# A limit on the gathers under way: Pool waits for the third one ahead to land

## The chip, the cores and the metric

The kernel runs on all eight cores of one Trainium2 chip. Each core runs the same program; layer 0 is computed in full by each of them, and of the last layer each returns its own 64 of the 512 tokens. The metric is the device time in microseconds (us) of the slowest core.

## What is computed

A decoder trunk of two residual layers over 512 tokens of width 1024, all in float32. Layer 0 is an attention layer, layer 1 a recurrent one; behind each stands a retrieval layer ("PEER"). The change lies in the retrieval layer of layer 0:

```python
def peer_ffn(h, w_q, sub_keys, u_tab, v_tab):
    ...
    q = jnp.einsum('bsd,de->bse', h, w_q)...reshape(B, S, PEER_HEADS, 2, PEER_HALF)
    s = jnp.einsum('bshcd,hckd->bshck', q, sub_keys)
    top_s, top_i = lax.top_k(s, K)
    ...
    ids = i1 * PEER_NKEYS + i2
    g = jax.nn.softmax(best_s, axis=-1)
    ...
        act = jax.nn.gelu(jnp.einsum('btd,bthkd->bthk', xb, u_tab[idb]), approximate=False)
        w = (gb * act)
        return jnp.einsum('bthk,bthkd->btd', w, v_tab[idb])
```

For each token, 8 heads pick 16 of 128 x 128 = 16384 experts each. An expert is a row of `u_tab` and a row of `v_tab`, 1024 numbers each: the token's product with the u row goes through a gelu, is weighed with the gate, and scales the v row that is added to the result.

## The kernel before

The retrieval layer of layer 0 (`peer`) has three stages of its own: the pick stage (`peer_pick`) finds the experts and gates, the gate stage (`peer_gates`) turns them into a dense matrix of gates, and the dense stage (`peer_dense`) computes the experts. It splits the 512 tokens in two kinds:

- 384 tokens are computed densely: all 16384 experts, 128 at a time, in 128 dense stages s. PE makes the products with 128 rows of u (`U`, 24 matmuls of 384 columns) and, after gelu and gates, the products with 128 rows of v (`V`, 18 matmuls of 512 columns). Each float32 operand is split in a high and a low part: ACT makes `v_hi`, `w_hi` and `u_hi`, DVE makes `w_lo` and `u_lo`, Pool makes `v_lo` (L2279). All of these are double-buffered. The u products of the first 74 dense stages (AHEAD) are made in the pick and gate stages and stored, so that dense stages 0 to 73 have `V` alone on PE, and load stored activations in place of u.
- 128 tokens (one per partition) are computed by gathering: 128 picks each, for which a u row and a v row are fetched by an indirect DMA (L1434), 256 gathers in all. One gather fetches one row for each of the 128 partitions. This is the class `Gather`. The rows land in a ring of 9 slots; DVE uses them in the fixed order `order` (L1455: u row times token, summed into `dots`; L1467: v row times weight, added into an accumulator), with the picks in batches of 16: two batches of u first, then v and u batches in turn.

Two semaphores control a gather n: `used` counts the rows that DVE has used, and Pool issues gather n once `used` has reached n - 8, which frees its slot; `landed[n % 9]` rises by 16 when the gather has landed, and DVE waits for it ahead of the use.

When are the gathers issued and used? In the gate stage 24 of them (0 to 23), spread evenly; Pool has no other work there. In the dense stage `per_stage` gives the rows that DVE uses in each dense stage: none in stages 0 to 3, one in each of 4 to 73, 162 in the 50 stages from 74 to 123 (three or four each), none in the last four. `first_row[s]` is the first row of stage s. Pool's loop is

```python
            split_v(0)
            for s in range(NK):
                if s + 1 < NK:
                    split_v(s + 1)

                for _ in range(ISSUES if s < FIRST_ROWS else 2 * ISSUES):
                    if issued < min(G.N, first_row[s] + G.SLOTS):
                        G.issue(pool, issued)
                        issued += 1
```

with ISSUES = 3 and FIRST_ROWS = 4: it splits v for the stage after, then issues gathers as far as the ring goes. DVE does in stage s, in this order: `u_lo`, the gates times activations for stage s + 1 (`w`, L2311), the rows of stage s, and `w_lo` of stage s + 1 (L2317). SP loads v (a pair of blocks when both blocks of the pair before the last have been split, L2176), the gate block of four stages (`g`, L2163), the stored activations, and from stage 74 on u (L2159). SP's loads and Pool's gathers are in two queues that the same 16 DMA engines serve.

The retrieval layer of layer 1 (`own_layer`) uses the same class with 28 slots. In it Pool already waits, for gathers 4 to 27, until the gather four ahead has landed (FLIGHT = 4). That loop is not changed.

Of the kernel before, what the change touches and what calls it, by code (L numbers as in the profile page):

```python
# [55 lines left out]
class Core:  # L56


    def __init__(self, nc, ctx, A):
        self.nc, self.A = nc, A  # L60
        self.sems = []
        self.out_stored = nc.alloc_semaphore(name="out_stored")
        self.h = ctx.enter_context(nc.sbuf_tensor("h", [P, TT, D], F32))
        self.ident = ctx.enter_context(nc.sbuf_tensor("ident", [P, P], F32))
        self.ps = [ctx.enter_context(nc.psum_tensor(f"bank{i}", [P, 512], F32)) for i in range(8)]
# [1338 lines left out]
class Gather:  # L1404
# [5 lines left out]

    B = 16

    def __init__(self, c, name, picks, u_tab, v_tab, rows, ids, gates, base, slots, acc, dots, act, w):

        self.u_tab, self.v_tab, self.rows, self.ids, self.gates = u_tab, v_tab, rows, ids, gates
        self.SLOTS, self.ring = len(slots), slots
        self.base, self.acc, self.dots, self.act, self.w = base, acc, dots, act, w
        self.landed = [c.sem(f"{name}_landed{i}") for i in range(self.SLOTS)]
        self.used, self.gelu, self.weighted = (c.sem(f"{name}_{s}") for s in ("used", "gelu", "weighted"))
        self.picks, self.tiles = picks, rows.shape[1]  # L1420
        B, batches = self.B, self.tiles * picks // self.B
        self.order = [("u", k) for k in range(2 * B)]
        for b in range(batches):
            self.order += [("v", k) for k in range(b * B, (b + 1) * B)]
            if b + 2 < batches:
                self.order += [("u", k) for k in range((b + 2) * B, (b + 3) * B)]
        self.at = {step: n for n, step in enumerate(self.order)}
        self.batches, self.N = batches, len(self.order)

    def issue(self, pool, n):  # L1430
        side, k = self.order[n]
        if n >= self.SLOTS:
            pool.wait_ge(self.used, n - self.SLOTS + 1)
        pool.indirect_dma_start(self.ring[n % self.SLOTS], None, self.u_tab if side == "u" else self.v_tab,  # L1434
                                bass.IndirectOffsetOnAxis(ap=self.ids[:, k:k + 1], axis=0)) \
            .then_inc(self.landed[n % self.SLOTS], 16)
# [904 lines left out]
def peer(c, A):  # L2341

    nc, name = c.nc, "peer0"
    Gm = nc.dram_tensor("gate_matrix", (P, NK // ROWS, STAGES, ROWS, STAGE), F32).ap()
    acts = nc.dram_tensor("acts_ahead", (AHEAD // 2, P, 2, TD), F32).ap()
    ROWS_USED = 24
    with ExitStack() as st:
        def sb(n, shape, dt=F32):
            return st.enter_context(nc.sbuf_tensor(f"{name}_{n}", shape, dt))
        hi, lo = sb("hn_hi", [P, KD, SEQ], F32R), sb("hn_lo", [P, KD, SEQ], F32R)  # L2350
        rows = sb("rows", [P, NG, D])
        ids, row_gates = sb("ids", [P, NG * PH * TOPK], U32), sb("row_gates", [P, NG * PH * TOPK])
        acts_stored = [c.sem(f"{name}_acts_stored{i}") for i in range(3)]
        picks, gates = ([sb(f"{n}{i}", [P, TD], F16) for i in range(2)] for n in ("picks", "gates"))
        iota = sb("iota", [P, NK, 2], F16)
        with ExitStack() as st3:
            W = PickInputs(c, name, st3, A)
            norm_block(c, f"{name}_norm", A["ffn_norm_g0"], hi, lo, W.first_loads, rows)
            peer_pick(c, f"{name}_pick", hi, lo, W, acts, acts_stored, picks, gates, iota, ids, row_gates)
        ring = sb("gather_ring", [P, 9, D])  # L2360
        acc = [[sb(f"gather_acc{t}_{i}", [P, D]) for i in range(2)] for t in range(NG)]
        dots, gather_act, gather_w = (sb(f"gather_{n}", [P, NG * PH * TOPK]) for n in ("dots", "act", "w"))
        G = Gather(c, f"{name}_gather", PH * TOPK, A["peer_u0"], A["peer_v0"], rows, ids, row_gates, c.h,
                   [ring[:, i, :] for i in range(ring.shape[1])], acc, dots, gather_act, gather_w)

        gate_acts = sb("gate_acts", [P, 2, 2, TD])
        gate_acts_stored = [c.sem(f"{name}_gate_acts_stored{i}") for i in range(2)]
        peer_gates(c, f"{name}_gate", hi, lo, A, acts, picks, gates, iota, Gm, G, ROWS_USED, gate_acts,
                   gate_acts_stored)
        peer_dense(c, f"{name}_dense", hi, lo, A, Gm, acts, G, ROWS_USED, gate_acts, gate_acts_stored)  # L2370
# [416 lines left out]
def build(nc, A, out):  # L2787
    with ExitStack() as ctx:
        c = Core(nc, ctx, A)
        c.make_recurrent(ctx)  # L2790
        constants(c, A)
        even_layer(c, A)
        c.end_layer()
        peer(c, A)
        c.end_layer()
        c.make_own(ctx)
        odd_layer(c, A, out)
        c.end_layer()
# [39 lines left out]
```

## Time and profile before

| | us |
|---|---|
| time of the kernel, median of 3 runs | 2307.84 |
| the three runs | 2244.6, 2322.51, 2307.84 |
| time of the profiled execution | 2251.17 |
| its span on the slowest core (core 1) | 2249.5 |
| spans of the eight cores | 2214.4 to 2249.5 |
| PE busy in the span | 1803.4 (80%) |
| DVE busy | 1637.1 (73%) |
| ACT busy | 760.9 (34%) |
| Pool busy | 1175.8 (52%) |

The span is the time from the first to the last instruction of a core; the profiled execution's own time is 1.7 us more. All times of rows are counted from the start of the span of core 1. The gate stage lies at about 760 to 980 us, the dense stage at about 980 to 1830 us. The DMA engines moved 476.10 MB in the span, of which 201.88 MB are gathers.

### The profile page before, as it was taken

To read this page: it belongs to the slowest core of one execution; us is meant where nothing else is said; L and a number is where in the kernel's file an instruction comes from. 1 tells how busy PE (TensorE), PEld (TensorE's weight loads), DVE (VectorE), ACT (ScalarE), POOL (GpSimd) and SP (SyncE) were. 2 spreads that over 40 slices of the span, in tenths; PEclk is the share of its full clock that TensorE was granted. 3 is DMA by queue.
4 is the path that set the end of the run, shared out by engine and by line. 5 is a ranking of instruction groups with operands and counts; after the bars stand their busy time and mean duration, and the time that the engine had idled before them with its cause. 6 is when DMAs were issued, how large, how long until landed. Compare 5 with 4: busy or idle time off the path is not lost. (4 is left out here: it accounts for less than half of the span.)

```text
span 2249.5 us, 25740 instructions; the slowest of 8 cores (2214.4 to 2249.5 us)
## 1 busy us (share of the span) xinstructions
PE 1803.4 (80%) x9053; PEld 1498.0 (67%) x9053; DVE 1637.1 (73%) x2857; ACT 760.9 (34%) x1258; POOL 1175.8 (52%) x764
## 2 busy tenths in 40 slices
PE   5897998889999888969999989999999979781000
PEld 4685555679999777867777779888888866540000
DVE  3533555527999598928989979898988865858778
ACT  4143555333333343522333333333333336630000
POOL 2433533244545411037778767777877725516861
PEclk9897999999999999979999999999999989895555
DMA  6331001254434599989899998999999917549996
GB/s 110 69 70 35 1 1 27 70 158 133 137 105 128 178 289 270 278 262 316 299 313 312 310 300 282 329 323 325 323 330 327 319 45 213 149 155 326 322 321 207
DMA packets 253183, 476.10 MB, mean 212 GB/s; under 512 B 33344, under 2 KB 152640, under 8 KB 253056
## 3 DMA queue, kind: packets, MB, share of 16 engines
q1 hardware_dynamic: 197616, 272.58, 40.1%
q0 software_dynamic: 55440, 201.88, 27.7%
q8 instruction: 73, 1.20, 0.2%
q14 instruction: 54, 0.44, 0.1%
HBM read 432.34 MB, written 42.07 MB: 211 GB/s over the span
## 5 line engine op out<-in xcount | busy, mean ns | idle before, releaser
L2279 POOL TENSOR_TENSOR peer_dense_v_lo<-peer_dense_v,peer_dense_v_hi 128x1024 fp32r<-128x1024 f32 x128 | 335.1, 2618 | 265.0 <-ACT peer_dense_v_hi L2240 263.7
L2214 PE MATMUL bank<-peer_dense_v_hi,peer_dense_w_hi 128*128 128x512 f32 x768 | 312.5, 407 | 65.8 <-DVE peer_dense_w_lo L2317 60.9
L2215 PE MATMUL bank<-peer_dense_v_lo,peer_dense_w_hi 128*128 128x512 f32 x768 | 304.9, 397 | 0.0
L2216 PE MATMUL bank<-peer_dense_v_hi,peer_dense_w_lo 128*128 128x512 f32 x768 | 304.5, 397 | 0.0
L2317 DVE TENSOR_TENSOR peer_dense_w_lo<-peer_dense_w,peer_dense_w_hi 128x384 fp32r<-128x384 f32 x128 | 229.9, 1796 | 57.9 <-ACT peer_dense_w_hi L2246 56.3
L2240 ACT ACTIVATE peer_dense_v_hi<-peer_dense_v 128x1024 fp32r<-128x1024 f32 x128 | 135.8, 1061 | 321.1 <-PE bank L2216 249.3
L2214 PEld LDWEIGHTS bank<-peer_dense_v_hi,peer_dense_w_hi 128*128 128x128 f32 x768 | 146.9, 191 | 125.4 <-issue 90.0
L1434 POOL DMA_INDIRECT peer_gather_ring<-in_peer_u,peer_ids x128 | 150.2, 1174 | 131.6 <-DVE peer_gather_dots L1455 95.2
L1467 DVE SCALAR_TENSOR_TENSOR peer_gather_acc<-peer_gather_ring,peer_gather_w,peer_gather_acc 128x1024 f32<-128x1024 f32 x126 | 195.4, 1576 | 25.4 <-DMA peer_gather_ring<-in_peer_v,peer_ids 20.9
L1455 DVE CUSTOM_DVE_ANT_0 peer_gather_ring<-peer_gather_ring,peer_rows 128x1024 f32<-128x1024 f32 x128 | 179.8, 1418 | 29.1 <-DMA peer_gather_ring<-in_peer_u,peer_ids 28.6
L1638 PE MATMUL bank<-peer_hn_hi,peer_pick_w_hi 128*128 128x384 f32 (+1 forms) x496 | 176.1, 355 | 11.3 <-POOL peer_pick_w_lo L1744 7.0
L1434 POOL DMA_INDIRECT peer_gather_ring<-in_peer_v,peer_ids x128 | 161.3, 1260 | 26.7 <-issue 21.5
L1639 PE MATMUL bank<-peer_hn_lo,peer_pick_w_hi 128*128 128x384 f32 (+1 forms) x496 | 174.7, 352 | 0.0
L1640 PE MATMUL bank<-peer_hn_hi,peer_pick_w_lo 128*128 128x384 f32 (+1 forms) x496 | 174.5, 352 | 0.0
L2216 PEld LDWEIGHTS bank<-peer_dense_v_hi,peer_dense_w_lo 128*128 128x128 f32 x768 | 147.4, 192 | 32.6
L1744 POOL TENSOR_TENSOR peer_pick_w_lo<-peer_u,peer_pick_w_hi 128x1024 fp32r<-128x1024 f32 x46 | 113.1, 2463 | 104.8 <-ACT peer_pick_w_hi L1687 104.8
L2215 PEld LDWEIGHTS bank<-peer_dense_v_lo,peer_dense_w_hi 128*128 128x128 f32 x768 | 147.4, 192 | 27.8
L2203 PE MATMUL bank<-peer_hn_hi,peer_dense_u_lo 128*128 128x384 f32 x432 | 145.1, 336 | 0.0
L2201 PE MATMUL bank<-peer_hn_hi,peer_dense_u_hi 128*128 128x384 f32 x432 | 144.9, 335 | 0.0
L2202 PE MATMUL bank<-peer_hn_lo,peer_dense_u_hi 128*128 128x384 f32 x432 | 144.7, 335 | 0.0
L2246 ACT ACTIVATE peer_dense_w_hi<-peer_dense_w 128x384 fp32r<-128x384 f32 x128 | 66.0, 515 | 216.5 <-DVE peer_dense_w L2311 207.3
L1638 PEld LDWEIGHTS bank<-peer_hn_hi,peer_pick_w_hi 128*128 128x128 f32 x496 | 94.3, 190 | 17.0 <-issue 7.2
(464 smaller groups left out, 4422.9 us busy)
## 6 DMA issues: line engine op xcount, KB each, us to landing
peer_dense_v<-in_peer_v SPq DMA_DIRECT2D x64, 1024.0 KB
peer_dense_u<-in_peer_uT SPq DMA_DIRECT2D x27, 1024.0 KB
gate_matrix<-peer_gate_stage SPq DMA_DIRECT2D x12, 2048.0 KB, 19.7
peer_dense_g<-gate_matrix SPq DMA_DIRECT2D x32, 768.0 KB
peer_u<-in_peer_uT SPq DMA_DIRECT2D x23, 1024.0 KB, 6.3
peer_gate_u<-in_peer_uT SPq DMA_DIRECT2D x14, 1024.0 KB
even_w_in<-in_even_w_in SPq DMA_DIRECT2D x22, 512.0 KB, 5.1
lru_w_in<-in_odd_w_in SPq DMA_DIRECT2D x20, 512.0 KB, 6.0
```

Of the source, the lines that this page charges most:

```text
L1434: pool.indirect_dma_start(self.ring[n % self.SLOTS], None, self.u_tab if side == "u" else self.v_tab, bass.IndirectOffsetOnAxis(ap=self.id ...
L1455: dve.tensor_tensor_reduce(row, row, self.rows[:, k // self.picks, :], 1.0, 0.0, ALU.mult, ALU.add, self.dots[:, k:k + 1]) \
L1467: dve.scalar_tensor_tensor(acc[:], row, w, acc[:], ALU.mult, ALU.add).then_inc(self.used, 1)
L1638: pe.matmul(o, wh, hi[:, k, tokens], start=(k == 0), stop=False)
L1639: pe.matmul(o, wh, lo[:, k, tokens], start=False, stop=False)
L1640: last = pe.matmul(o, wl, hi[:, k, tokens], start=False, stop=(k == KD - 1))
L2203: last = pe.matmul(o, ul, hi[:, k, tokens], start=False, stop=(k == KD - 1))
L2214: pe.matmul(o[:], wh, vh, start=(x == 0), stop=False)
L2215: pe.matmul(o[:], wh, vl, start=False, stop=False)
L2216: last = pe.matmul(o[:], wl, vh, start=False, stop=(x == NK - 1))
L2279: pool.tensor_tensor(v_lo[:, x % 2], v[:, x // 2 % 2, x % 2], v_hi[:, x % 2].bitcast(F32), ALU.subtract).then_inc(S["v_lo"], 1)
L2317: dve.tensor_tensor(w_lo[:, x % 2], w[:, x % 2], w_hi[:, x % 2].bitcast(F32), ALU.subtract).then_inc(S["w_lo"], 1)
```

## The change

`Gather` gets an argument `flight`. With it, Pool waits ahead of gather n, for n of 3 and above, until gather n - 3 has landed. The gate and dense stages pass 3; the gathers of layer 1 are as before. The order of all instructions, the ring and the loops are the same.

```diff
-    def __init__(self, c, name, picks, u_tab, v_tab, rows, ids, gates, base, slots, acc, dots, act, w):
+    def __init__(self, c, name, picks, u_tab, v_tab, rows, ids, gates, base, slots, acc, dots, act, w, flight=None):
...
-        self.picks, self.tiles = picks, rows.shape[1]
+        self.picks, self.tiles, self.flight = picks, rows.shape[1], flight
...
         if n >= self.SLOTS:
             pool.wait_ge(self.used, n - self.SLOTS + 1)
+        if self.flight and n >= self.flight:
+            m = n - self.flight
+            pool.wait_ge(self.landed[m % self.SLOTS], 16 * (m // self.SLOTS + 1))
         pool.indirect_dma_start(self.ring[n % self.SLOTS], None, self.u_tab if side == "u" else self.v_tab,
...
-                   [ring[:, i, :] for i in range(ring.shape[1])], acc, dots, gather_act, gather_w)
+                   [ring[:, i, :] for i in range(ring.shape[1])], acc, dots, gather_act, gather_w, flight=3)
```

## Rows read from the trace of the kernel before

**Rows 1.** The span in 40 equal slices of 56 us; DMA in tenths.

```profile
DMA  6331001254434599989899998999999917549996
GB/s 110 69 70 35 1 1 27 70 158 133 137 105 128 178 289 270 278 262 316 299 313 312 310 300 282 329 323 325 323 330 327 319 45 213 149 155 326 322 321 207
```

**Rows 2.** Busy time by stretch, with PE clock, DMA share and GB/s.

```profile
1200.00:1300.00 100.00, 94.05 (x383) 71.95 (x383) 90.64 (x70) 32.30 (x45) 78.20 (x44) 0.97 0.95 314
1600.00:1700.00 100.00, 92.17 (x460) 81.93 (x459) 87.50 (x92) 32.51 (x46) 76.51 (x48) 1.00 0.99 327
```

**Rows 3.** DMA issues with the size of each.

```profile
peer_dense_v<-in_peer_v SPq DMA_DIRECT2D x64, 1024.0 KB
peer_dense_u<-in_peer_uT SPq DMA_DIRECT2D x27, 1024.0 KB
...
peer_dense_g<-gate_matrix SPq DMA_DIRECT2D x32, 768.0 KB
```

**Rows 4.** Timeline of SP's queue, two v loads 19 pairs apart.

```profile
1409.81 0.37 SPq L2176 DMA_DIRECT2D peer_dense_v<-in_peer_v  x1
...
1753.95 0.37 SPq L2176 DMA_DIRECT2D peer_dense_v<-in_peer_v  x1
```

**Rows 5.** Waits from 1370 to 1830 us: total us, times, longest us.

```profile
POOL peer_dense_v_lo L2279 <- ACT peer_dense_v_hi L2240: 81.6, 41, 6.2
...
DVE peer_gather_ring L1455 <- DMA peer_gather_ring<-in_peer_u,peer_ids: 28.6, 18, 2.6
PE bank L2214 <- DVE peer_dense_w_lo L2317: 25.9, 25, 2.1
...
DVE peer_gather_acc L1467 <- DMA peer_gather_ring<-in_peer_v,peer_ids: 20.9, 17, 2.9
...
ACT peer_dense_v_hi L2240 <- DMA peer_dense_v<-in_peer_v: 1.1, 1, 1.1
```

**Rows 6.** Timeline of Pool: gathers 183 and 189, start and duration.

```profile
1587.54 1.33 POOL L1434 DMA_INDIRECT peer_gather_ring<-in_peer_u,peer_ids  x1 [0.27 <-issue]
...
1602.30 0.94 POOL L1434 DMA_INDIRECT peer_gather_ring<-in_peer_u,peer_ids  x1 [0.27 <-issue]
```

**Rows 7.** Timeline of DVE: first uses of rows 183 and 193.

```profile
1603.69 3.05 DVE L1455 CUSTOM_DVE_ANT_0 peer_gather_ring<-peer_gather_ring,peer_rows 128x1024 f32<-128x1024 f32 x1 [1.32 <-DMA peer_gather_ring<-in_peer_u,peer_ids]
...
1631.75 2.30 DVE L1467 SCALAR_TENSOR_TENSOR peer_gather_acc<-peer_gather_ring,peer_gather_w,peer_gather_acc 128x1024 f32<-128x1024 f32 x1 [2.51 <-DMA peer_gather_ring<-in_peer_v,peer_ids]
```

**Rows 8.** Timelines of Pool and PE: a split of v and its product.

```profile
1612.94 3.18 POOL L2279 TENSOR_TENSOR peer_dense_v_lo<-peer_dense_v,peer_dense_v_hi 128x1024 fp32r<-128x1024 f32 x1 [2.16 <-ACT peer_dense_v_hi L2240]
...
1624.57 0.47 PE L2214 MATMUL bank<-peer_dense_v_hi,peer_dense_w_hi 128*128 128x512 f32 x1 [0.38 <-DVE peer_dense_w_lo L2317]
```

**Rows 9.** Timeline of Pool in layer 1: first and fifth gather.

```profile
2016.83 1.00 POOL L1434 DMA_INDIRECT own_room_a<-in_peer_u,own_a_ids  x1 [22.75 <-DVE own_a_ids L2709]
...
2022.24 0.94 POOL L1434 DMA_INDIRECT own_room_a<-in_peer_u,own_a_ids  x1 [0.80 <-DMA own_room_a<-in_peer_u,own_a_ids]
```

**Rows 10.** Timeline of Pool: gathers 24, 27, 32, 33 and 98.

```profile
996.04 1.10 POOL L1434 DMA_INDIRECT peer_gather_ring<-in_peer_u,peer_ids  x1 [0.16 <-issue]
...
1003.14 1.11 POOL L1434 DMA_INDIRECT peer_gather_ring<-in_peer_u,peer_ids  x1
...
1012.76 0.94 POOL L1434 DMA_INDIRECT peer_gather_ring<-in_peer_v,peer_ids  x1 [0.27 <-issue]
...
1025.91 1.10 POOL L1434 DMA_INDIRECT peer_gather_ring<-in_peer_v,peer_ids  x1
...
1328.73 1.10 POOL L1434 DMA_INDIRECT peer_gather_ring<-in_peer_v,peer_ids  x1
```

**Rows 11.** Waits from 1000 to 1370 us.

```profile
ACT peer_dense_v_hi L2240 <- DMA peer_dense_v<-in_peer_v: 49.4, 11, 5.8
...
PE bank L2214 <- DVE peer_dense_w_lo L2317: 19.3, 13, 4.0
```

**Rows 12.** Waits from 760 to 1000 us.

```profile
POOL peer_gather_ring L1434 <- DVE peer_gather_dots L1455: 95.2, 15, 8.3
```

## The prediction

> **What bounds the kernel now.** The strip of the span in 40 slices comes first: the DMA engines are full from the gate stage to the end of the dense stage, at some 300 to 330 GB/s [rows 1]. The table by stretches then parts the dense stage in two. In its first part (stages 0 to 73, about 980 to 1370 us) PE is busy 94% and DMA 95%; in its second (from stage 74, about 1370 to 1810 us) DMA stands at 0.99 and 327 GB/s while PE is busy 92% [rows 2]. I call the second the full part: per stage it loads two 512 KB weight blocks (v and u, each loaded as a 1024 KB pair), a quarter of a 768 KB gate block, and 162/50 = 3.24 gathered rows of 128 x 1024 x 4 bytes = 512 KB [rows 3].
>
> Does that fill the engines? Between the first and the last v load taken there lie 19 pairs of stages in 1753.95 - 1409.81 = 344.1 us, 18.1 us for a pair, 9.06 us for a stage [rows 4]. Bytes of a pair: 2 x 1.049 + 0.393 = 2.49 MB for SP's queue, and 6.48 x 0.524 = 3.40 MB of gathers, 5.89 MB together; at 327 GB/s that is 18.0 us. So the full part runs exactly at what DMA delivers: 7.6 us of a pair are SP's bytes, 10.4 us the gathers' (1.60 us for one gather). No order of issue makes it faster; only idle DMA time makes it slower.
>
> The chain of waits says the same from the other side. In the full part DVE stands 28.6 + 20.9 = 49.5 us for gathers to land, PE 25.9 us for the w_lo that DVE makes behind them, and ACT only 1.1 us for v from SP's queue [rows 5]. The gathers are what comes last there.
>
> **The change, part by part.** It removes nothing and moves no instruction. It adds one wait on Pool ahead of each gather from the fourth on: gather n is issued only when gather n-3 has landed. So at most three gathers are under way, where the ring of 9 slots alone was the limit before. How many were under way? Counting the issues in order, gather 183 (the first is 0) went out at 1587.54, its landing released DVE at 1603.69, and 189 had been issued by then: seven under way, and 16.15 us from issue to landing [rows 6, 7]. The others of the full part that DVE waited for show mostly six to eight. The new wait therefore binds in the full part.
>
> Behind the waiting instruction on Pool stand the next gathers of the stage and then the split of v for the stage after (2.4 to 3.2 us). Who waits for that: PE's V products, and SP's next v load. One split, at 1612.94 to 1616.12, was for the V product that began at 1624.57, and it was DVE's w_lo that this one had waited for: 8.4 us of slack against PE [rows 8]. Pool itself waited 81.6 us in 41 stages for ACT's v_hi, 2.0 us each, so it can take in that much more wait in a stage before it falls behind at all [rows 5].
>
> What three under way can carry, bounded from both sides. Pool's first and fifth gather of the last stage, where a limit of four stands in the code, are 2022.24 - 2016.83 = 5.41 us apart, with little else on DMA [rows 9]; three in 5.4 us are 1.8 us each, against 1.60 at full rate. The 5.4 us also say that a gather takes some 3.8 us beyond the 1.6 of its bytes. With SP's loads beside them and the ring full, the ten landings from 183 to 193 came in 1631.75 - 1603.69 = 28.1 us, 2.8 us each [rows 7], three in 8.4 us; at even shares of the two queues it would be 3.2 us each, three in 9.6. What is needed is 9.06/3.24 x 3 = 8.4 us. So beside SP's loads three just keep up or fall somewhat short, and alone they nearly keep up.
>
> Falling short beside SP's loads costs nothing by itself: what the gathers leave, SP's queue takes, and is done sooner. The cost is what stays idle when only gathers are left. At even shares SP's 7.6 us of bytes take 15.2 us, in which 7.6/1.6 = 4.75 gathers come; 1.73 of the pair's 6.48 are left for a stretch alone, where they cost 1.8 for 1.6 us, 0.35 us. Pool is away from its gathers for the split and the wait before it, 2.7 + 2.0 = 4.7 us in a stage; three in flight cover 3 x 1.6 = 4.8 us of that at full rate, less if one of them was near its end, and then up to the 3.8 us of a restart lie bare. One such gap in a pair, at a quarter of its length since most absences fall beside SP's loads, is 0.9 us. Sum: 1.25 us in a pair, 0.62 in a stage, in 50 stages **+31 us**. Ends: 0, if SP's queue always has something to move, and 50 x (9.6 x 3.24/3 - 9.06) = 50 x 1.3 = +65 us, if even shares held all the time. I take the value from the two-phase sum because the rows show both phases.
>
> The first part of the dense stage: one gather in a stage; gathers 33 to 98 were issued between 1025.91 and 1328.73, 4.66 us apart, so the one three ahead is 14 us old [rows 10]. A landing takes 5.4 us alone, and with two ahead of it beside loads at most 3.8 + 3 x 3.2 = 13.4, in most places far less since at one in 4.66 us no queue forms. So the wait is open when Pool comes to it. I take **0**, between 0 and +5. ACT's 49.4 us for v there [rows 11] come from v queued behind the gate block on SP's queue, not from a backlog of gathers.
>
> The head of the dense stage is another matter. Pool issues three gathers after each of the first splits: at 996.04 the first, 1003.14 the fourth, 1012.76 the ninth [rows 10], each split of v right behind a triplet. DMA is nearly full there [rows 1]. At 6 to 9 us for a landing the fourth passes at once or waits 2 us, the sixth waits some 2 to 5 us, the ninth 3 to 8 us, and the two splits move with them; PE at this point has no work beside V. Against that v gets DMA time from the later gathers. I take **+5 us**, between -3 and +10.
>
> The gate stage: Pool has nothing but gathers, and waited 95.2 us in 15 places for DVE to free slots [rows 12], 6.3 us each beside some 1.2 of issue, so its gathers stand over 7 us apart. The third one ahead is over 20 us old. Only the first nine, issued as one burst now, are paced, and DVE uses them at that same distance. **0**, between -3 and +2. The stages before and after are untouched: **0**.
>
> Here two rules of the Trainium skill weigh in, both from the page "DMA: Bandwidth & Descriptors". The section "Anatomy of one DMA — SWDGE (gpsimd) path" gives a DMA about 2.0 us plus its bytes at 436 GB/s, which for 512 KB is 3.2 us, an estimate; by it three under way would never fall short and the full part would stay as it is (+0). The 5.4 us of the last stage speak against it. The section "Queues, rings and completion order" has each engine go round robin between queues with work, so that the depth of a queue wouldn't change its share; by the rows, the 2.8 us a gather above are 187 GB/s of 327, or 57%, with six or seven queued, not far from it; by the rule a queue of three keeps its half, which is the share the sum takes.
>
> **The sum** is 31 + 5 = +36 us on the profiled execution's 2251.17: 2287 us. That execution lies 6.6 us above the lowest of the three runs shown and 56.7 us below their median, and two of the three are above 2300; I stay with the profiled level and let the upper end of the range take in a part of that scatter.
>
> **The rivals.** *A: DMA stays full.* Gathers' three are enough, SP's loads and gathers only trade places; the full part keeps its 9.06 us and the landings DVE waits for come as now. For it: DVE's use of the ring is tied to landings already, and PE's slack at the split is 8 us. Against it: the ring's deep reserve is what has kept DMA at 0.99 while Pool was away. It gives 2251 to 2256.
>
> *B: three under way set the pace, and Pool's order makes it worse.* At the end of stage s Pool must have seen gather first_row[s]+5 land, nearly all rows of the next stage, before it may split v for the stage after. DVE needs the same landing for its w_lo, so both come due together, but Pool still has 1.2 us of issue and 2.7 us of split to do behind it, DVE 1.2 + 0.5. The price is up to 65 us of short supply (above), with +5 at the head, and some 0.3 us in a stage, 15 us, for v's splits that come last: +50 to +85, 2300 to 2336. It decides once a landing with three under way takes over 8.4 us on the mean.
>
> *C: less backlog helps the loads.* ACT stands 49.4 us for v in the first part, in 11 places, and PE 19.3 us for w_lo [rows 11]. If the gathers of the head, 9 x 1.6 = 14.4 us of DMA time ahead of need, yield to v, and v lands sooner later on, half of the 49.4 comes back: 2226. Against it: DMA's bytes stay the same, and the gathers of that part come one at a time.
>
> **How the numbers follow.** Forecast (full part +31, head +5) 0.42; B 0.28; A 0.20; C 0.10. A measurement of this kernel tells about 2% (45 us) from no change. Range: C is left out at its far end and B mostly taken in, with the runs' scatter above: 2240 to 2345. Slower by over 2% needs over 2296: most of B and the upper end of the forecast, 0.31. Faster by over 2% would be under 2206, which no case reaches but by scatter: 0.04. Within 2%: 0.65.
>
> **What the profile after would show.** In the full part: DMA share 0.92 to 0.96 instead of 0.99 and v loads 19.3 us apart for a pair instead of 18.1; idle time of Pool's gathers put down to gathers landing, some 2 to 4 us in a stage; DVE's wait for gathers at or above 49.5 us. In the first part Pool's gathers keep their distance of 4.66 us and show next to no wait for a landing. In the gate stage only gathers 3 to 8 wait. If DMA stays at 0.99 the full part has lost nothing (A); if PE's waits name v_lo or Pool, B; if ACT's wait for v in the first part shrinks, C. The prediction fails if a landing beside SP's loads takes much less, or more, than the 7 to 9.6 us assumed.

## The result, and the profile after

The changed kernel took 2296.49 us, the median of four runs (2294.75 to 2300.03). Against the kernel before the ratio is 1.0238, with a 95% interval of 1.0213 to 1.0264: 2.4% slower. Three of the four runs of before lie above 2300 us, in a slower state, and the ratio leaves them out, so that it stands against the level of the fourth, 2244.6 us, and not against the median of 2304.37. The profiled executions took 2251.17 us before and 2300.03 after, 49 us more.

Where are these 49 us? First the issues of gathers 103 and 255, which bound the full part, in the timeline of Pool, before and after:

```profile
1368.28 1.77 POOL L1434 DMA_INDIRECT peer_gather_ring<-in_peer_v,peer_ids  x1
...
1789.02 1.75 POOL L1434 DMA_INDIRECT peer_gather_ring<-in_peer_v,peer_ids  x1 [0.16 <-issue]
```

```profile
1365.33 1.77 POOL L1437 DMA_INDIRECT peer_gather_ring<-in_peer_v,peer_ids  x1
...
1844.19 1.09 POOL L1437 DMA_INDIRECT peer_gather_ring<-in_peer_v,peer_ids  x1
```

420.7 us before, 478.9 after, 58.2 more. Over all eight cores the median of this distance goes from 420.2 to 477.1, 57 us. Up to gather 103 the changed kernel is 3 us ahead, and behind the dense stage both take the same 424 to 425 us. Everything is lost in the full part.

But 57 us is more than was lost. A limit also makes Pool issue the last gather later relative to its use: from the issue of gather 255 to the end of the last V product 38.8 us pass before and 33.4 after. From gather 103 to that end it is 458.3 us before and 509.7 after: 51 us, which fits the 49 of the whole. (The 424 us above count from DVE's last w_lo; from the end of the last V product it is 422.4 and 420.7 us by the cores' median.) What follows gives both, the distance from gather 103 to gather 255 ("the distance") and the time from gather 103 to the end of the last V product ("to the end"), since the whole time also holds the scatter of the other stages.

The strip of 40 slices shows it at a glance, the DMA share in tenths and GB/s, beside [rows 1]:

```profile
DMA  6230001334434699989999988898888827359997
GB/s 113 65 74 28 1 1 55 89 127 138 132 98 154 191 286 275 272 279 315 317 303 317 315 291 291 299 295 294 285 267 284 280 83 206 119 165 287 316 325 254
```

From slice 26 on, where before has 9 and 320 to 330 GB/s, it shows mostly 8 and some 270 to 300 GB/s. The table by stretches, beside [rows 2], says the same of two stretches of 100 us (PE, PE loads, DVE, ACT, Pool, clock, DMA share, GB/s):

```profile
1200.00:1300.00 100.00, 94.55 (x395) 72.13 (x394) 93.54 (x74) 33.20 (x46) 80.54 (x44) 1.00 0.94 314
1600.00:1700.00 100.00, 85.18 (x388) 74.58 (x388) 73.10 (x77) 28.40 (x40) 61.65 (x39) 0.91 0.85 274
```

The first part is as it was. In the full part DMA has 15% idle, and PE, DVE and Pool are less busy too. From gather 103 to gather 255, before and after:

```profile
1368.28:1789.02 420.74, 395.81 (x1975) 354.08 (x1974) 365.20 (x357) 137.83 (x191) 324.71 (x200) 1.00 0.98 322
```

```profile
1365.33:1844.19 478.86, 424.59 (x2013) 376.60 (x2012) 353.13 (x364) 141.21 (x195) 320.51 (x199) 0.95 0.86 286
```

Waits of the full part, from 1370 us to the end of the dense stage (us in total, times, longest), beside [rows 5]:

```profile
DVE peer_gather_acc L1470 <- DMA peer_gather_ring<-in_peer_v,peer_ids: 62.4, 27, 6.8
DVE peer_gather_ring L1458 <- DMA peer_gather_ring<-in_peer_u,peer_ids: 59.8, 27, 6.0
POOL peer_gather_ring L1437 <- DMA peer_gather_ring<-in_peer_u,peer_ids: 59.8, 26, 4.5
POOL peer_gather_ring L1437 <- DMA peer_gather_ring<-in_peer_v,peer_ids: 54.9, 29, 4.6
PE bank L2217 <- DVE peer_dense_w_lo L2320: 41.6, 15, 5.7
...
POOL peer_dense_v_lo L2282 <- ACT peer_dense_v_hi L2243: 18.3, 4, 8.9
...
PE bank L2217 <- POOL peer_dense_v_lo L2282: 6.2, 2, 3.6
```

Pool now stands 114.7 us for landings, and no longer 81.6 but 18.3 us for ACT; up to the issue of gather 255 it is 0.2 us for ACT where it was 59.6. DVE stands 122.2 us for landings, 49.5 before; PE follows it, through w_lo. PE waits for v_lo itself only 6.2 us.

What a hole in DMA looks like, in the stretches around one of them:

```profile
1642.00:1644.00 2.00, 0.79 (x5) 0.47 (x3) 0.31 (x1) 0.00 (x0) 0.00 (x0) 1.00 1.01 412
1644.00:1646.00 2.00, 0.46 (x1) 0.49 (x2) 2.00 (x4) 0.00 (x0) 1.31 (x1) 0.79 0.36 147
1646.00:1648.00 2.00, 2.00 (x6) 1.52 (x6) 2.00 (x3) 0.90 (x2) 1.65 (x2) 0.50 0.29 35
1648.00:1654.00 6.00, 6.00 (x31) 5.39 (x30) 5.96 (x6) 2.23 (x3) 5.01 (x3) 0.95 0.99 335
```

and one microsecond of it by itself:

```profile
1646.00:1647.00 1.00, 1.00 (x4) 0.71 (x4) 1.00 (x3) 0.00 (x0) 0.95 (x1) 0.50 0.00 0
```

and the timelines of DVE, SP's queue and Pool in it:

```profile
1643.69 1.23 DVE L1458 CUSTOM_DVE_ANT_0 peer_gather_ring<-peer_gather_ring,peer_rows 128x1024 f32<-128x1024 f32 x1 [5.08 <-DMA peer_gather_ring<-in_peer_u,peer_ids]
...
1646.60 0.37 SPq L2162 DMA_DIRECT2D peer_dense_u<-in_peer_uT  x1
...
1644.43 1.31 POOL L1437 DMA_INDIRECT peer_gather_ring<-in_peer_v,peer_ids  x1 [2.59 <-DMA peer_gather_ring<-in_peer_u,peer_ids]
1646.05 1.29 POOL L1437 DMA_INDIRECT peer_gather_ring<-in_peer_v,peer_ids  x1 [0.30 <-issue]
1647.64 1.31 POOL L1437 DMA_INDIRECT peer_gather_ring<-in_peer_v,peer_ids  x1 [0.31 <-issue]
```

Gather 190 lands at 1643.69, 9.5 us after its issue at 1634.16. Pool answers with 193 at once, and then issues 194 and 195 without a wait: 191 and 192 had landed within 3 us of it. So the three came nearly together. 193 and 194 are already issued, at 1644.43 and 1646.05, but no byte of them moves before 1647: from issue to first byte 193 takes some 2.7 us. SP's next u load goes out only at 1646.60, since it waits for DVE's u_lo, which stands behind the same landing. DMA runs at 0.36 and 0.29 for 4 us: both queues are dry at once.

PE pays too. It stood from 1642.8 to 1645.5 for w_lo, and in that pause its granted clock fell: from 1645.2 to 1648.6 it is at the lower of its two levels, 0.50 (1.2 GHz). From gather 103 to 255 the slowest core is at that level for 51 us, before for 0, and PE's busy time grows from 395.8 to 424.6 us for the same products. No run tests this apart. That it sets the pace is unlikely: Pool's splits waited 0.2 us for ACT, which follows PE, and the gathers wait for landings.

### The profile page after: what moved, and what is told of

The parts are those of the page before. It is cut to its first block and busy times, and to the rows that moved or that the text cites. A ratio compares the mean times of both kernels' runs of the same rounds, so it can differ in the third digit from the quotient of the medians.

```text
span 2298.3 us, 25987 instructions; the slowest of 8 cores (2261.5 to 2298.3 us)
## 1 busy us (share of the span) xinstructions
PE 1817.2 (79%) x9053; PEld 1507.7 (66%) x9053; DVE 1627.4 (71%) x2857; ACT 761.0 (33%) x1258; POOL 1196.3 (52%) x764
## 5 line engine op out<-in xcount | busy, mean ns | idle before, releaser
L2282 POOL TENSOR_TENSOR peer_dense_v_lo<-peer_dense_v,peer_dense_v_hi 128x1024 fp32r<-128x1024 f32 x128 | 317.8, 2483 | 193.0 <-ACT peer_dense_v_hi L2243 191.2
L2217 PE MATMUL bank<-peer_dense_v_hi,peer_dense_w_hi 128*128 128x512 f32 x768 | 318.9, 415 | 98.5 <-DVE peer_dense_w_lo L2320 76.5
L2218 PE MATMUL bank<-peer_dense_v_lo,peer_dense_w_hi 128*128 128x512 f32 x768 | 311.8, 406 | 0.0
L2219 PE MATMUL bank<-peer_dense_v_hi,peer_dense_w_lo 128*128 128x512 f32 x768 | 311.2, 405 | 0.0
L1437 POOL DMA_INDIRECT peer_gather_ring<-in_peer_u,peer_ids x128 | 159.8, 1248 | 191.1 <-DMA peer_gather_ring<-in_peer_u,peer_ids 76.9
L2217 PEld LDWEIGHTS bank<-peer_dense_v_hi,peer_dense_w_hi 128*128 128x128 f32 x768 | 151.7, 198 | 159.4 <-issue 123.8
L2320 DVE TENSOR_TENSOR peer_dense_w_lo<-peer_dense_w,peer_dense_w_hi 128x384 fp32r<-128x384 f32 x128 | 216.1, 1688 | 55.7 <-ACT peer_dense_w_hi L2249 53.6
L1470 DVE SCALAR_TENSOR_TENSOR peer_gather_acc<-peer_gather_ring,peer_gather_w,peer_gather_acc 128x1024 f32<-128x1024 f32 x126 | 181.2, 1461 | 63.1 <-DMA peer_gather_ring<-in_peer_v,peer_ids 62.4
L1458 DVE CUSTOM_DVE_ANT_0 peer_gather_ring<-peer_gather_ring,peer_rows 128x1024 f32<-128x1024 f32 x128 | 167.2, 1315 | 60.1 <-DMA peer_gather_ring<-in_peer_u,peer_ids 60.0
L1641 PE MATMUL bank<-peer_hn_hi,peer_pick_w_hi 128*128 128x384 f32 (+1 forms) x496 | 176.1, 355 | 11.3 <-POOL peer_pick_w_lo L1747 7.0
L2301 DVE TENSOR_TENSOR peer_dense_u_lo<-peer_dense_u,peer_dense_u_hi 128x1024 fp32r<-128x1024 f32 x54 | 104.0, 1926 | 5.5 <-ACT peer_dense_u_hi L2237 5.5
```

The costliest lines, as they stand in the source:

```text
L1458: dve.tensor_tensor_reduce(row, row, self.rows[:, k // self.picks, :], 1.0, 0.0, ALU.mult, ALU.add, self.dots[:, k:k + 1]) \
L1470: dve.scalar_tensor_tensor(acc[:], row, w, acc[:], ALU.mult, ALU.add).then_inc(self.used, 1)
L1641: pe.matmul(o, wh, hi[:, k, tokens], start=(k == 0), stop=False)
L2217: pe.matmul(o[:], wh, vh, start=(x == 0), stop=False)
L2218: pe.matmul(o[:], wh, vl, start=False, stop=False)
L2219: last = pe.matmul(o[:], wl, vh, start=False, stop=(x == NK - 1))
```

## The experiments

Each group shared a chip and the runs of the kernel before; a ratio is against those. Distances are medians over the eight cores where two numbers are compared, and of the slowest core where "core" is said. All of them, in us, with the run that each is to be read against:

| run | distance | to the end | against | loss to the end |
|---|---|---|---|---|
| before | 420.2 | 458.3 | | |
| after, limit 3 | 477.1 | 509.7 | before | 51 |
| e1_full_only | 470.9 | 502.8 | before | 44 |
| e2_not_full | 417.7 | 457.1 | before | -1 |
| e3_flight8 | 419.4 | 457.2 | before | -1 |
| e4_flight4 | 432.9 | 468.9 | before | 11 |
| e8_flight5 | 420.3 | 455.5 | before | -3 |
| e13_flight2 | 603.7 | 634.8 | before | 176 |
| e5_order_only | 439.1 | 475.0 | before | 17 |
| e6_vdve_free | 415.5 | 459.1 | before | 1 |
| e7_vdve_flight3 | 460.5 | 492.3 | e6 | 33 |
| e9_u3_free | 420.6 | 456.2 | before | -2 |
| e10_u3_flight3 | 459.0 | 492.1 | e9 | 36 |
| e11_light_free | 390.7 | 428.2 | before | -30 |
| e12_light_flight3 | 420.6 | 452.2 | e11 | 24 |
| e14_vdve_again | 416.3 | 460.7 | before | 2 |
| e15_vdve_flight5 | 423.4 | 459.0 | e14 | -2 |

**Where is it lost?** The wait was given to a part of the gathers:

```diff
-        if self.flight and n >= self.flight:
+        if self.flight and n >= 103:                   # e1_full_only
+        if self.flight and self.flight <= n < 103:     # e2_not_full
```

> The wait for the third one ahead stands only before gathers 103 and above (the full part); the gate stage, the head and the first part are as before. If the loss is made in the full part, as the distances of the issues say (478.9 us from gather 103 to 255, against 420.7), this run shows all of it: ratio to the kernel before 1.022 to 1.027. If a part comes from the head of the dense stage, or from waits in the gate stage, it shows less: 1.015 to 1.020.

Ratio 1.0209 (1.016 to 1.0258), distance 470.9 us, 44 of the 51 us to the end. The ratio falls just short of what was expected, and its interval holds the 1.0238 of the changed kernel: most of the loss, perhaps all of it, is made here.

> The counterpart: the wait stands only before gathers 3 to 102 (gate stage, head, first part). Loss in the full part alone: 0.998 to 1.002 of the kernel before; gather 33 is issued 2 to 3 us later, and that is gone by gather 103. If the head's 5 us of the prediction were real: 1.002. If less backlog helps the v loads of the first part (the third rival): 0.99 to 0.996.

Ratio 1.0024 (1.0005 to 1.0042), distance 420.7 (core). Nothing in the full part. ACT's wait for v in the first part is a little shorter, 41.0 us by the cores' median against 49.1, but the kernel is no faster for it. The 0.24%, some 5 us, are as large as the head's term in the prediction. In the changed kernel the head looks as it was described (Pool's timeline, gathers 27 and 28):

```profile
1005.94 0.95 POOL L1437 DMA_INDIRECT peer_gather_ring<-in_peer_u,peer_ids  x1 [2.98 <-DMA peer_gather_ring<-in_peer_u,peer_ids]
1008.13 0.94 POOL L1437 DMA_INDIRECT peer_gather_ring<-in_peer_u,peer_ids  x1 [1.23 <-DMA peer_gather_ring<-in_peer_u,peer_ids]
```

By the cores' median gather 33 is issued 47.4 us after the first v load of the dense stage, 44.6 before, but gather 103 at 380.8 against 381.8; the 3 us seen at gather 33 are gone there, and the profiles don't show where the 5 us would be, so the head's share is not settled beyond that interval.

**Is it the instruction, and how does it go with the number?** One constant, flight = 8, 5, 4 and later 2:

> The same added wait instruction before each gather, but for the eighth one ahead, which the ring of 9 slots holds to nearly as strictly already. Every theory of a limit says no change: 0.998 to 1.002. If the instruction itself, or Pool's queue with one more wait in it, costs, 253 waits at 0.05 to 0.2 us each would show as 13 to 50 us: 1.006 to 1.022.

Ratio 0.9981 (0.9957 to 1.0005), distance 419.4. The added wait costs nothing that can be measured.

> Four under way instead of three. Supply theory: with three, 9.45 us pass from a gather to the one three later in the full part, which is all landing (8 to 10 us) and little else; four in 9.5 to 10.5 us would be 2.4 to 2.6 us each, below the 2.8 us that are needed, so the loss falls from 53 us to 0 to 15 us: 1.000 to 1.007. Order theory (any wait for a landing on Pool delays the split of v behind it, whatever the number): Pool still waits for landings in each stage and the loss falls only by a third or so: 1.012 to 1.018.

There is no ratio; its lowest time is 2265.69 us, the lowest of before 2248.78. Distance 433 us, 13 over before (core: 435.6), and 11 us to the end, within what the supply theory expected and well below the two thirds of the loss that the order theory expected to stay.

> Five under way. The distance from gather 103 to 255 was 478.9 us with three, 435.6 with four, 420.7 with the ring alone. Supply theory: landings with five take 12 to 14 us, Pool waits only now and then, distance 420 to 426 us and a ratio of 0.999 to 1.003. If each limit costs by Pool's waiting as such: 428 us and 1.003 to 1.006.

Ratio 1.0008 (0.9967 to 1.0049), distance 420.3. Pool still waits for landings, 45.5 us in all (core), and it costs nothing: that much waiting of Pool has no price as such.

> Two under way. Where DVE waited for a landing in the full part, it came on the mean 9.2 us after the issue with three under way, 10.9 with four, 16.3 with seven or so. A straight line through them, 3.8 + 1.8 us for each gather under way, says 7.4 us with two. Theory of the closed loop (k gathers come per landing time plus some 0.3 us for Pool's answer): 152 gathers in 76 x 7.7 = 585 us, 165 us over the kernel before, ratio 1.07 to 1.08. If Pool's waiting has a price of its own in each stage, not bound to the landing, the step from three to two costs no more than that from four to three (45 us): distance 520 us, ratio 1.045.

Ratio 1.1007 (1.0949 to 1.1065), distance 603.4 (core), 183 us over before, with DMA at 0.66 and 227 GB/s. The distance lies 18 us above the 585 of the closed loop. The ratio was expected at 1.07 to 1.08: part of the rest lies ahead of gather 103, which is issued 408.9 us after the first v load of the dense stage by the cores' median, against 381.8 before. Pool's waits in the full part:

```profile
POOL peer_gather_ring L1437 <- DMA peer_gather_ring<-in_peer_v,peer_ids: 134.9, 40, 7.3
POOL peer_gather_ring L1437 <- DMA peer_gather_ring<-in_peer_u,peer_ids: 106.7, 26, 7.6
```

Set side by side (core; the landing is the mean from issue to DVE's release, over those gathers that DVE waited for, the next column the median of the eight cores' means; the period is that of k gathers, distance x k / 152):

| under way, k | landing, us | landing, 8 cores, us | period of k, us | distance, us |
|---|---|---|---|---|
| 2 | 7.2 | 7.2 | 7.9 | 603.4 |
| 3 | 9.2 | 8.8 | 9.5 | 478.9 |
| 4 | 10.9 | 10.6 | 11.5 | 435.6 |
| 5 | 12.8 | 12.4 | 13.8 | 420.7 |
| ring of 9 (some 7) | 16.3 | 16.5 | - | 420.7 |

With two, three and four the period is the landing plus 0.3 to 0.8 us: k gathers come per landing, and that is the pace of the whole stage. In part this is arithmetic, since a loop that always has k under way can have no other period; what the runs add is that Pool's answer costs little, and how long a landing takes. From five on the period that the full DMA dictates, 2.77 us a gather, is longer than the landing divided by k, and the limit is open. The landings lie near 3.8 + 1.8 us for each gather under way: what stays when the queue gets shorter is half of a landing with two and two fifths with three. These are the late ones. Over all gathers of the full part the mean is 8.2 us in e1_full_only and 9.4 in e4_flight4 (core).

**Is it Pool's order?** Free issue, but Pool waits ahead of its next split for the landing that the changed kernel would have made it wait for:

```diff
                     if issued < min(G.N, first_row[s] + G.SLOTS):
                         G.issue(pool, issued)
                         issued += 1
+                m = issued - 4
+                if s >= AHEAD and m >= 0:
+                    pool.wait_ge(G.landed[m % G.SLOTS], 16 * (m // G.SLOTS + 1))
```

> The gathers are issued as freely as in the kernel before, up to nine under way, but from stage 74 on Pool waits behind the gathers of each stage until the fourth last issued has landed, the landing that the changed kernel makes it wait for ahead of the last one. So the split of v stands behind the same landing, and the queue of gathers stays deep. Order theory (the split comes late, PE and the next loads with it): most of the 58 us in the full part, ratio to the kernel before 1.018 or more. Supply theory (three under way carry too little): 0.998 to 1.004.

Ratio 1.0085 (1.0035 to 1.0134), distance 439.1, 19 us over before, 17 to the end. Between the two theories. Its waits (core, full part) stand ahead of the split:

```profile
POOL peer_dense_v_lo L2279 <- DMA peer_gather_ring<-in_peer_v,peer_ids: 49.5, 19, 5.4
...
POOL peer_dense_v_lo L2279 <- DMA peer_gather_ring<-in_peer_u,peer_ids: 21.8, 8, 4.8
```

They also let the queue run down to three before the next gathers go out, which is the supply theory's cause in a weaker dose (4.5 under way at DVE's landings). So 17 to 19 us is a bound from above on the order alone, not its price.

**Is it Pool's absence at the split?** v_lo is made by DVE, between its rows and w_lo; Pool has only gathers (the definition and split_v(0) move too):

```diff
@@ vector
                 for n in range(first_row[s], first_row[s + 1]):
                     G.use(dve, n)
+                if s + 1 < NK:
+                    split_v(s + 1)
...
@@ gpsimd
-                if s + 1 < NK:
-                    split_v(s + 1)
```

> No limit, and the low part of v is made by DVE, ahead of its w_lo, so that Pool has nothing but gathers in the dense stage. This is the pair's base. DVE gets 1.1 to 1.2 us more in each of 128 stages, and loses the 2 us by which Pool's split stretches one of its instructions in most stages, so it comes out even or a little lighter; DMA is full in the full part, so 0.99 to 1.01 of the kernel before.

Ratio 0.9978 (0.994 to 1.0016), distance 415.5.

> The limit of three with Pool's split moved to DVE: Pool can answer a landing at once. If the loss is Pool's absence (2.5 us of split in a stage while a landing stands unanswered), at most 15 us of the 58 stay in the full part: ratio to the run without limit 1.000 to 1.008. If three under way carry too little by themselves, since a landing beside the loads takes 9 us, most of it stays: 1.015 to 1.025 over the run without limit.

Ratio 1.011 (1.0047 to 1.0173), 1.3% over the run without limit: between what the two theories expected. Distance 460, 45 us over its base, but here the distance misleads most, since the base issues gather 255 so early (43.6 us ahead of the end, 29.8 with the limit). To the end it is 33 us over its base, of 51; by the ratios 1.3% of 2.4. Pool waits 204.6 us for landings (core) and is ready at nearly each, and still more than half of the loss stays. The landing is 8.8 us, the period of three 9.05. Pool's absence, with what else the move changed, is the smaller part, some 18 us.

**Are the two dry queues the cause?** A third pair of buffers for u, with 8 slots in the ring for its room:

```diff
-        u, v = sb("u", [P, 2, 2, KD, P]), sb("v", [P, 2, 2, D])
+        u, v = sb("u", [P, 3, 2, KD, P]), sb("v", [P, 2, 2, D])
...
-        ring = sb("gather_ring", [P, 9, D])
+        ring = sb("gather_ring", [P, 8, D])
```

> Base of a pair: no limit, a third pair of buffers for u, so that SP may have one more 1 MB load of u queued, and for its room the ring has 8 slots in place of 9. DMA is full in the full part already, so the distance from gather 103 to 255 stays at 418 to 426 us and the ratio to the kernel before at 0.998 to 1.004.

Ratio 1.0004 (0.9962 to 1.0046), distance 420.6.

> The same with the limit of three. In the changed kernel the DMA share falls to 0.2 to 0.4 for about 4 us where SP's u load is still waiting for DVE's split of u, which stands behind the landing of a gather, and the three gathers land together. Theory of the two dry queues: with one more u load ahead, SP's queue bridges that hole, and the distance falls from 477 us to 450 or less, ratio 1.013 or less. Theory of the landing: three under way carry three per landing of 9 us, whatever SP has queued (more beside them makes a landing longer): 465 to 485 us, ratio 1.018 to 1.026.

Distance 459, 38 over its base where it was 57; to the end 36 where it was 51. There is no ratio; the profiled executions took 2320.76 us with the limit and 2276.52 without. Between the two theories again: a deeper queue of SP gives back some three tenths of the loss, the period of three stays at a landing (8.6 us) and half a microsecond.

**Does it need a full DMA?** Half of SP's loads of u and v is left out in the full part, and the second block of each pair keeps old data (the cut for v; that for u is alike):

```diff
-                sp.dma_start(v[:, q % 2], v_rows[:, 2 * q:2 * q + 2, :]).then_inc(v_loaded[q % 2], 16)
+                if 2 * q < AHEAD + 4:
                     sp.dma_start(v[:, q % 2], v_rows[:, 2 * q:2 * q + 2, :]).then_inc(v_loaded[q % 2], 16)
+                else:
+                    sp.dma_start(v[:, q % 2, 0], v_rows[:, 2 * q, :]).then_inc(v_loaded[q % 2], 16)
```

> Leaves work out: in the full part SP loads only the first block of each pair of u and of v, the second keeps old data; all products and splits are made as before. SP's bytes of a pair of stages fall from 2.49 to 1.44 MB, the sum with the gathers to 4.84 MB or 14.8 us at 327 GB/s, less than PE's 16.6 us. No limit here: distance from gather 103 to 255 from 420 to 392 to 405 us.

Distance 390.7 us, PE busy all of it; ratio 0.9845 (0.9744 to 0.9946).

> The same work left out, with the limit of three. Both supply theories: a landing beside half the loads takes 6.5 to 7.5 us, three of them per 7.7 us are needed, so most of the 57 us is gone: distance 395 to 415 us, 0 to 12 above the run without limit. If the price were Pool's waiting as such, whatever DMA has to do, 30 us or more would stay.

Distance 420.6, 30 us over its base, 24 to the end: both supply theories as I had put them are refuted in their number, and the 30 us are what was expected if Pool's waiting had a price as such. e8_flight5 speaks against that, since Pool waits as long there (45.5 us, here 46.4, core) and nothing is lost; here the landing itself is still too long. The stretches of the full part, first without and then with the limit (core):

```profile
1382.00:1778.00 396.00, 396.00 (x1972) 360.52 (x1971) 367.77 (x363) 136.89 (x191) 343.13 (x200) 0.98 0.86 284
```

```profile
1392.00:1813.00 421.00, 408.03 (x2017) 367.14 (x2015) 353.40 (x367) 141.99 (x196) 330.84 (x199) 0.98 0.81 268
```

DMA has a fifth of its time idle, and the gathers are late all the same: the landing is 7.4 us and the period of three 8.3, where PE would take 7.7. Lighter traffic shortens the landing by only 1.8 us of 9.2. The loss needs no full DMA, only a stage in which three gathers are wanted in less time than a landing and Pool's answer take.

**A version better than both.** The variant with v_lo on DVE, more rounds, without and with a limit of five:

> The run with DVE making the low part of v, without limit, once more with five rounds: it may beat both kernels. In its profile gathers 33 to 103 took 315 us on the cores' median against 338 and 103 to 255 took 415 against 420, together 28 us less, yet its ratio came to 0.998 with one core far behind the others. If the gain is real and that core was disturbed: 0.985 to 0.992. If it is given back behind the dense stage: 0.995 to 1.000.

Ratio 0.9965 (0.9942 to 0.9989), distance 416.3 (core: 413.8).

> The same with a limit of five. With Pool free, a landing with three took 8.8 us, with five 12 to 13, and 13.8 us are what five may take at this pace: no loss to the run without limit, within 0.998 to 1.003 of it. If a shorter queue of gathers lets v through in the first part of the dense stage, where the ring is otherwise refilled at once, up to 0.995 of it.

Ratio 0.9963 (0.9937 to 0.9989). Both are 0.35% faster than the kernel before, some 8 us, clear of their interval but less than a third of the 28 us that were read from the stages; the limit neither helps nor harms. The table of distances says why the 28 were too many. In the first, gathers 33 to 103 took 316.4 us by the cores' median, against 337.5 in the trace of before; but in the other runs whose code is before's in this part (e1, e5, e11) they took 334.1, 330.4 and 330.7, so 14 to 18 us are nearer the truth than 21. To the end of the dense stage nothing is gained (460.7 against 458.3), and from there to the end of the kernel both take 422 us. The trace of before is of an execution of 2251.17 us, where before took 2234.37 in this group. What is left between these numbers and the 8 us is open.

## Why the prediction was wrong

- **What bounds the full part** was read rightly: DMA at 0.99, 9.06 us a stage, landings last. The wait costs something there and hardly elsewhere, as e1_full_only and e2_not_full show. The signs named for the profile after came: the DMA share fell below 0.99 (to 0.86, not 0.92 to 0.96), Pool's waits name landings at 2.4 us a stage (114.7 us in 46.9 stages of 3.24 gathers), and DVE's wait grew to 122.2 us. A pair of stages took 20.4 us, not 19.3.
- **The step that failed is the price in the full part, +31 us where the runs show 51** (57 by the distance). The prediction put the full part together from a stretch beside SP's loads, where falling short was free, and a stretch alone, where three gathers came in 5.4 us. The second is false. The 5.41 us of [rows 9] were those of the first gather of a stage, with nothing ahead of it on DMA. A few rows later in the same timeline, still under a limit of four, stood the number that was wanted:

```profile
2031.73 0.94 POOL L1434 DMA_INDIRECT own_room_b<-in_peer_u,own_a_ids  x1 [0.27 <-issue]
...
2040.30 0.94 POOL L1434 DMA_INDIRECT own_room_b<-in_peer_u,own_a_ids  x1 [1.77 <-DMA own_room_b<-in_peer_u,own_a_ids]
```

  The gather of 2031.73 released the fourth behind it at 2040.30: 8.6 us. With half of SP's loads away a landing with three under way still took 7.4 us. 5.4 us is the price of one gather with nothing ahead of it, not of three, and the 3.8 us beyond a gather's bytes are paid in every round of three, not once in a gap. The mechanism that holds is rival B's first half, three under way set the pace, at 1.1 us a stage (51 us in 46.9 stages), near the upper bound of 1.3 that the prediction had worked out and then set aside. B was to decide once a landing took over 8.4 us on the mean: those that DVE waited for took 9.2 (core), 8.8 by the cores' median.
- **"Falling short beside SP's loads costs nothing"** failed too. SP's loads don't take what the gathers leave, because SP's next load waits for splits on DVE and Pool that stand behind the same landings. The third u pair gave back 15 of the 51 us (19 of the 57), which is at least a part of that link.
- **Rival B's second half**, v's split as the last to come, is the smaller one: PE waited 6.2 us for v_lo, order alone costs at most 17 to 19 us, and with the split off Pool 18 of the 51 us were gone. The 8.4 us of slack in [rows 8] fit the short wait for v_lo; they are one split.
- **Rival A** (DMA stays full) and **rival C** (v loads gain in the first part) are refuted: DMA at 0.86, and e2_not_full above 1. C's sign in the profile did come, weakly: ACT's wait for v in the first part went from 49.4 to 37.4 us (by the cores' median from 49.1 to 44.7). It is worth nothing in time.
- **Head +5**: the waits are there (3.0 and 1.2 us), the ratio of e2_not_full allows 1 to 9 us, the profile shows 3 us at gather 33 and none at 103. Open. **First part 0**: right. **Gate stage 0**: its length held. Pool waited for landings five times at its start, 25 us in all, at gathers 3, 5 and 6, which were foreseen, and at 9 and 12, which were not; it had nothing else to do.
- **The level and the sign.** The sum stood on the profiled execution's 2251.17 us. Against the median on record, 2307.84, its 2287 us reads as a gain of 0.9%, though the mechanism says a loss; the ratio says a loss of 2.4% where the sum said 1.6% on the profiled level. That the measured 2296.49 lies in the range owes something to a range drawn wide for the scatter of the runs; within 2%, which had 0.65, did not come.
- **The two rules of the Trainium skill**, both from "DMA: Bandwidth & Descriptors". The cost of the section "Anatomy of one DMA — SWDGE (gpsimd) path", 3.2 us for such a transfer as an estimate, was below the landings here: 5.4 us for a first gather with little else on DMA, 7.2 us with two under way beside SP's loads. The round robin of "Queues, rings and completion order" is not tested by any run. The gathers' share of the bytes, 58 to 59% before and after (152 x 0.524 MB in 478.9 us are 166 GB/s of 286; 189 of 322 before), looks like a confirmation and is none: the program fixes it, 3.40 of the 5.89 MB of a pair of stages, however the queues are served. The same holds for the 57% in the prediction.

## What to carry to other kernels

A limit of k transfers under way is a closed loop: it carries k transfers per landing, so compare k divided by the need per microsecond with the landing at that k and in that traffic, and take the landing from a transfer in the middle of a stream, not from the first one. Here the need was one gather in 2.77 us and the landing 3.8 + 1.8 k, with 0.3 to 0.8 us for the answer: five need 13.1 to 13.6 us of 13.8 and pass, four need 11.3 to 11.8 of 11.1 and don't. Idle DMA time is not filled by the other queue if that queue's next request hangs, over splits and buffers, on the landings that are late. And a distance between two issues is a poor yardstick for a change that moves issues: measure to the end of the work that they feed.

## What the runs showed of the hardware

- A gather of 128 rows of 4 KB that DVE waited for landed 7.2, 9.2, 10.9 and 12.8 us after its issue on the mean with two to five under way beside SP's loads, and 16.3 us with some seven. Taking away half of SP's loads brought 9.2 down to 7.4.
- With DMA otherwise idle, the first bytes of gather 193 moved some 2.7 us after its issue: issued at 1644.43, 0 GB/s from 1646 to 1647.
- A DVE instruction beside Pool's split of v takes longer: in the trace of before the 80 w_lo of the dense stage that ran into one took 2.54 us in the median, the other 48 took 0.55.
- Gathers 190, 191 and 192 landed within 3 us though issued over 4 us. It is no rule: over the full part of e1_full_only the median time from one landing to the second behind it was 6.5 us, that between their issues 6.2 (core).
- A wait that is nearly always met already, ahead of each of some 250 gathers, cost nothing measurable (0.9981, up to 1.0005).
